# Expert tiles regrouped from 27 to 26 (96 and 32 slots in one), gate/up weights loaded in halves, shared expert moved

## The chip, the cores and the metric

One core of a Trainium2 chip. The metric is the device time of one execution in microseconds (us); smaller is better. The kernel before took 1664.55 us (median of 3 runs, 1661.73 to 1668.31).

## The reference, cut to what matters

Two layers over 256 latent tokens of width 1024: a Mamba-2 mixer, then a mixture of experts (MoE), then a Conformer convolution, then a second MoE. The MoE is where the change lies. Each token goes to 8 of 64 experts, each a SwiGLU network with a hidden width of 256, and to one shared expert of the same size:

```python
def moe_ffn(h, router_w, router_b, w_gate, w_up, w_down, s_gate, s_up, s_down):
    scores = sigmoid(h @ router_w)              # 256 x 64
    ...                                         # group-limited top 8, gates normalised to 2.5
    def expert_block(rows, e):
        xb = h[rows]
        return (silu(xb @ w_gate[e]) * (xb @ w_up[e])) @ w_down[e]
    routed = sum over experts of the weighted rows
    shared = (silu(h @ s_gate) * (h @ s_up)) @ s_down
    return routed + shared
```

All of it is float32. An expert's gate and up weights are 2 MiB (2.097 MB, 128 partitions x 4096 floats), its down weights 1 MiB (1.049 MB), so the 64 experts of a layer are 201 MB that must come from HBM, whatever the tokens do. With 256 tokens and 8 experts each, an expert has 32 tokens on average; on the reference's inputs the fullest expert beyond the first six has 92 tokens in layer 0 and 76 in layer 1.

## The kernel before, in words

`moe` runs the experts in **tiles** of 128 slots. `groups` makes the plan: experts 0 to 5 come first, in three tiles of two experts (they are loaded before the routing is known); the other 58 are ranked by their number of tokens, and the string `ORDER` says how many experts share each tile: 1 expert with 128 slots, 2 with 64 each or 4 with 32 each. That makes 27 tiles: 4 of one, 16 of two and 7 of four experts.

For each tile g, TensorE (block `pe`) does, in this order:
- the gate/up products, L1136: for each of 8 slices k of the width, one matmul of 128 rows x (slots of the expert) columns against 512 columns of weights, per expert. A float32 matmul stands as two records in the trace. The matmuls of the tile's experts go to different columns of the array (64 or 32 wide), so that they can run at the same time. Before the first, `gu_landed` of each expert is waited for; after the last, `gu_ps` is raised;
- most of the scatter of the tile before (L1113), the slot weights and the transposed placement (L1148, L1151), the gather of the next tile's tokens (L1096), a transpose of the activation (L1158), the rest of the scatter, and the turn of the gathered tokens (L1104);
- the down products, L1173, again one group of columns per expert, after a wait for `dn_landed` of each; `y_ps` is raised behind each half.

The weights lie in 6 slots for gate/up and 7 for down; expert n of the plan uses slot n % 6 and n % 7. Only SyncE (block `sp`) issues their loads, in one order written out by hand: for each tile its gate/up loads (L904), each behind a wait until `gu_ps` says that the slot's last user is through, then its down loads (L908), behind `y_ps`. Whatever waits there holds back all that follows. Slot 4 of the down weights (`dny`) holds the shared expert's down weights first, so down 4 is loaded only when `shared_done` is raised. Expert 5's gate/up slot (`gux`) holds the shared expert's gate/up weights first.

The shared expert's input products (`shared_in`, L1033) are in four parts; part 3 stands behind the gate/up products of tile 0. Its output products (`shared_out`, L1087) stand behind the gate/up products of tile 1; they start the accumulation in `pa`, to which every scatter adds.

If an expert had more tokens than slots, `overflow` would take the rest, two experts at a time.

Of the kernel before, what the change touches and what calls it, by code (L numbers as in the profile page):

```python
# [35 lines left out]
ORDER = "222422224124212241242214224"  # L36
# [99 lines left out]
def build(nc, a):  # L136

    with ExitStack() as ctx:
        c = Core(nc, ctx)
        c.gu = c.sb("gu", [P, 2 * GU_PAIR])  # L140
        c.dn = c.sb("dn", [P, 2 * DN_PAIR])
        c.x = c.sb("x", [P, TT, D])
        c.hT = c.sb("hT", [P, KD, 2 * T])
        c.cst = c.sb("cst", [P, C_N])
        c.vec = c.sb("vec", [P, V_N])
        c.rows = c.sb("rows", [P, R_N])
        c.adac = c.sb("adac", [P, 10 * KD])
# [4 lines left out]
        c.gu_landed = [[nc.alloc_semaphore(name=f"gu_landed{layer}{i}") for i in range(GU_SLOTS)] for layer in range(2)]  # L152
# [695 lines left out]
def moe_buffers(c, s, layer):  # L848
# [38 lines left out]
    c.stage_sems += m.gu_landed  # L887
# [9 lines left out]

def load_gate_up(sp, c, a, layer, n, expert):

    sp.dma_start(gate_up_slot(c, n), a["gate_up"][E * layer + expert]).then_inc(c.gu_landed[layer][n], 16)  # L900
# [19 lines left out]
def groups():  # L920

    first = {1: FIXED, 2: TOP, 4: MID}
    made = [(n, 2) for n in range(0, FIXED, 2)]
    for n in (int(x) for x in ORDER[FIXED // 2:]):
        made.append((first[n], n))
        first[n] += n
    assert (first[1], first[2], first[4]) == (TOP, MID, E)
    return made


def own_place(dve, c, m, out, at, n):

    places = c.cst[:, C_IOTA:C_IOTA + P // n].unsqueeze(1).unsqueeze(1).broadcast_to([P, TT, n, P // n])
    rank = m.rk[:, :, at].unsqueeze(3).broadcast_to([P, TT, n, P // n])
    return dve.tensor_tensor(out[:].rearrange("p t (b s) -> p t b s", b=n), places, rank, ALU.is_equal)


def moe(nc, c, a, m, layer):
# [34 lines left out]
    before = [sum(n for _, n in plan[:g]) for g in range(len(plan))]  # L973
    home = [g for g, (_, n) in enumerate(plan) for _ in range(n)]

    with nc.Block() as block:
        @block.sync
        def _(sp):
# [7 lines left out]
            load_any_gate_up(sp, a, m, layer, 4, 4, m.gu_landed[4])  # L986
            sp.wait_ge(tab_ready, 1)
            for g, (col, n) in enumerate(plan):
                if g < FIXED // 2:
                    continue  # L990
                own = range(before[g], before[g] + n)
                e = [sp.value_load(m.tab[0:1, col + i:col + i + 1], min_val=0, max_val=E - 1) for i in range(n)]
# [17 lines left out]
        def _(pe):  # L1010
# [69 lines left out]
            def shared_out():  # L1080

                pe.wait_ge(wb_ready, 1)
                pe.wait_ge(sact_ready, 1)
                for t in range(TT):
                    for h in range(2):
                        for j in range(2):
                            mm = pe.matmul(pa[:, 2 * t + h, :], sact[:, T * j + P * t:T * j + P * (t + 1)], sdw[:, j, 512 * h:512 * (h + 1)], start=j == 0, stop=False, skip_group_check=True)  # L1087
# [20 lines left out]
            def scatter(g, banks):  # L1108

                pe.wait_ge(y_lo, 2 * g + 2)  # L1110
                for t, h in banks:
                    for part in range(2):
                        mm = pe.matmul(pa[:, 2 * t + h, :], m.st[:, g % 2, P * t:P * (t + 1)], m.ys[:, part, 512 * h:512 * (h + 1)],  # L1113
                                       start=False, stop=False, skip_group_check=True)
# [6 lines left out]
            shared_in(2, range(4, KD))  # L1121
            pe.wait_ge(sgu_act, 1)
            for g, (col, n) in enumerate(plan):
                rows = [slice(P // n * i, P // n * (i + 1)) for i in range(n)]
# [22 lines left out]
                for t in range(TT):  # L1147
                    pe.matmul(pt[:, 3, T:T + 3 * n], m.sb[:, t, :], m.wb[:, t, :, col:col + n], start=t == 0, stop=t == TT - 1)  # L1148
# [30 lines left out]
        def _(act):  # L1179
# [39 lines left out]
            for g in range(last + 1):  # L1219
                act.wait_ge(gu_ps, g + 1)  # L1220
# [13 lines left out]
        def _(dve):  # L1234
# [68 lines left out]
            signal(dve, own_place(dve, c, m, m.sr, slice(*two(plan, 0)), plan[0][1]), s_ready, 1)  # L1303
            signal(dve, own_place(dve, c, m, m.sb, slice(*two(plan, 0)), plan[0][1]), sb_ready, 1)
# [21 lines left out]
            ch.link(dve.tensor_scalar(cap, rank, TOP - 0.5, 2.0, ALU.is_lt, ALU.mult))  # L1326
            ch.link(dve.scalar_tensor_tensor(out=cap, in0=rank, scalar=MID - 0.5, in1=cap, op0=ALU.is_lt, op1=ALU.add))
            ch.link(dve.tensor_scalar(over, rank, FIXED - 0.5, -2.0, ALU.is_lt, ALU.mult))
# [32 lines left out]
            for g, (col, n) in enumerate(plan):  # L1361
                if g < last:
                    dve.wait_ge(x_ps, 2 * g + 2)
                    signal(dve, own_place(dve, c, m, m.sr, slice(*two(plan, g + 1)), plan[g + 1][1]), s_ready, g + 2)
# [3 lines left out]
                for i in range(n):  # L1368
                    rows = slice(P // n * i, P // n * (i + 1))
# [12 lines left out]
                if g < last:  # L1382
                    signal(dve, own_place(dve, c, m, m.sb, slice(*two(plan, g + 1)), plan[g + 1][1]), sb_ready, g + 2)
# [6 lines left out]


def two(plan, g):
    return plan[g][0], plan[g][0] + plan[g][1]
# [526 lines left out]
```

## Time and profile before

| | |
|---|---|
| median of 3 runs | 1664.55 us |
| the profiled execution: its time / its span | 1661.83 us / 1660.0 us |
| MoE of layer 0: first gate/up product to last scatter | 498.25 to 978.0 us |
| MoE of layer 1: the same | 1165.97 to 1645.7 us |
| TensorE matmul busy | 1510.5 us (91%) |
| HBM read | 526.45 MB |
| mean granted TensorE clock | 0.968 of 2.4 GHz |

The two MoE stages are 58% of the span. A busy TensorE is not one at its peak: the ends of matmuls are modelled, and the distance from start to start says what one costs.

### The profile page before, as it was taken

The numbers are of one execution on the slowest core, as the hardware profiler recorded it, in microseconds if no ns is written. First come the engines' busy times: TensorE is split into PE (matmuls) and PEld (weight loads), VectorE is DVE, ScalarE is ACT, GpSimd is POOL, SyncE is SP. The second block draws the span as 40 slices with busy tenths as digits, with TensorE's granted clock in tenths as the row PEclk, the third lists the DMA queues.
The fourth block names the chain that finished last, engine by engine and source line by source line (L and its number), as shares of the span: only waits on it lengthen the run. The fifth ranks groups of instructions, "written<-read, shape, count | busy, mean of one in ns | idle before, by whom it ended". The sixth has DMA issues, their size and how long they took to land. (4 is left out here: it accounts for less than half of the span.)

```text
span 1660.0 us, 19883 instructions
## 1 busy us (share of the span) xinstructions
PE 1510.5 (91%) x7586; PEld 791.4 (48%) x7586; DVE 657.7 (40%) x1311; ACT 412.9 (25%) x720; POOL 3.7 (0%) x6
## 2 busy tenths in 40 slices
PE   4999999999969799999999849986979999999994
PEld 2655556566444344444434318644534444443441
DVE  2677787778162122222222227625313222222222
ACT  3333333333031122222212211033112222221221
POOL 0000000000000000000000000000000000000000
PEclk9999999999989899999999979998989999999997
DMA  9666566745257799999999928308979999999993
GB/s 376 274 247 253 222 237 251 266 178 202 89 234 306 283 426 427 424 427 424 425 426 425 425 105 333 85 15 331 374 306 417 426 424 427 424 427 424 425 427 149
DMA packets 58201, 529.89 MB, mean 319 GB/s; under 512 B 6821, under 2 KB 10341, under 8 KB 15482
## 3 DMA queue, kind: packets, MB, share of 16 engines
q1 hardware_dynamic: 58106, 528.61, 77.7%
q8 instruction: 61, 1.00, 0.2%
q14 instruction: 34, 0.28, 0.0%
HBM read 526.45 MB, written 2.14 MB: 318 GB/s over the span
## 5 line engine op out<-in xcount | busy, mean ns | idle before, releaser
L1136 PE MATMUL pt<-gu,bc 128*32 128x512 f32 (+2 forms) x1408 | 296.6, 609 | 22.7 <-DMA gu<-in_gate_up 20.4
L388 PE MATMUL pa<-hT,gu 128*128 128x512 f32 (+1 forms) x512 | 198.3, 543 | 1.9 <-ACT hT L601 1.9
L1370 DVE TENSOR_REDUCE wsl<-pt 64x1 f32<-64x3 f32 (+2 forms) x128 | 20.2, 158 | 431.2 <-PE pt L1151 428.8
L1136 PEld LDWEIGHTS pt<-gu,bc 128*32 128x32 f32 (+2 forms) x1408 | 88.6, 127 | 183.3 <-issue 153.8
L1173 PE MATMUL pt<-dn,actT 128*64 128x512 f32 (+2 forms) x592 | 161.7, 600 | 0.0
L1388 DVE TENSOR_TENSOR ys<-pt,ys 128x512 fp32r<-128x512 f32 x108 | 74.7, 692 | 178.6 <-ACT ys L1230 178.6
L1136 PE MATMUL pt<-guy,bc 128*64 128x512 f32 (+2 forms) x320 | 141.3, 594 | 3.0 <-DMA guy<-in_gate_up 3.0
L1136 PE MATMUL pt<-gux,bc 128*64 128x512 f32 (+1 forms) x320 | 143.7, 600 | 0.0
L388 PEld LDWEIGHTS pa<-hT,gu 128*128 128x128 f32 x512 | 97.1, 191 | 91.2 <-issue 87.4
L1113 PE MATMUL pa<-ys,st 128*128 128x512 f32 x432 | 130.3, 424 | 2.9 <-DVE ys L1388 2.9
L1221 ACT ACTIVATE sg<-pt 128x256 f32<-128x256 f32 x54 | 20.7, 384 | 387.9 <-PE pt L1136 387.9
L1096 PE MATMUL pt<-hr,sr 128*128 128x512 f32 x432 | 113.3, 404 | 0.0
L1230 ACT CAST ys<-pt 128x512 fp32r<-128x512 f32 x108 | 63.2, 586 | 177.7 <-PE pt L1173 177.7
L1209 ACT COPY bc<-pt 128x512 f32<-128x512 f32 x108 | 63.3, 586 | 156.7 <-PE pt L1096 156.7
L1113 PEld LDWEIGHTS pa<-ys,st 128*128 128x128 f32 x432 | 73.8, 188 | 53.7 <-issue 39.2
L1173 PE MATMUL pt<-hT,actT 128*64 128x512 f32 (+2 forms) x288 | 93.4, 627 | 0.0
L1173 PE MATMUL pt<-dny,actT 128*32 128x512 f32 (+1 forms) x144 | 71.5, 643 | 20.8 <-issue 20.7
L223 DVE SCALAR_TENSOR_TENSOR conv_out<-bc,vec,conv_out 128x512 f32<-128x512 f32 (+1 forms) x128 | 87.7, 685 | 4.5
L1136 PEld LDWEIGHTS pt<-guy,bc 128*64 128x64 f32 (+2 forms) x320 | 43.6, 139 | 86.1 <-issue 81.3
L1096 PEld LDWEIGHTS pt<-hr,sr 128*128 128x128 f32 x432 | 77.1, 188 | 14.1
L1339 DVE COPY bc<-pt 128x512 f32<-128x512 f32 x54 | 37.4, 692 | 97.3 <-PE pt L1104 97.3
L1173 PEld LDWEIGHTS pt<-dn,actT 128*64 128x64 f32 (+2 forms) x592 | 45.8, 132 | 57.9 <-issue 57.9
(335 smaller groups left out, 1718.2 us busy)
## 6 DMA issues: line engine op xcount, KB each, us to landing
gu<-in_gate_up SPq DMA_DIRECT2D x88, 2048.0 KB, 23.1
dn<-in_down SPq DMA_DIRECT2D x74, 1024.0 KB, 23.6
guy<-in_gate_up SPq DMA_DIRECT2D x20, 2048.0 KB, 22.4
gux<-in_gate_up SPq DMA_DIRECT2D x20, 2048.0 KB, 25.7
hT<-in_down SPq DMA_DIRECT2D x36, 1024.0 KB, 27.2
dn<-in_ada_rest SPq DMA_DIRECT2D x28, 1024.0 KB, 16.8
gu<-in_w_in SPq DMA_DIRECT2D x7, 3072.0 KB, 11.0
dny<-in_down SPq DMA_DIRECT2D x18, 1024.0 KB, 25.8
```

Of the source, the lines that this page charges most:

```text
L223: ins = dve.scalar_tensor_tensor(out=out, in0=at(tap), scalar=w(tap), in1=out, op0=ALU.mult, op1=ALU.add)
L388: mm = pe.matmul(out[:, 0:2 * T - t0], w[:, k, :], c.hT[:, k, t0:2 * T], start=k == 0, stop=k == KD - 1)
L1096: mm = pe.matmul(pt[:, 1 + h, :], m.sr[:, t, :], m.hr[:, part, t, 512 * h:512 * (h + 1)], start=part + t == 0, stop=part + t == 2)
L1113: mm = pe.matmul(pa[:, 2 * t + h, :], m.st[:, g % 2, P * t:P * (t + 1)], m.ys[:, part, 512 * h:512 * (h + 1)], start=False, stop=False, sk ...
L1136: mm = pe.matmul(pt[rows[i], 0, :], XT[:, k, rows[i]], m.gu[at % GU_SLOTS][:, 512 * k:512 * (k + 1)], start=k == 0, stop=k == KD - 1)
L1173: mm = pe.matmul(pt[rows[i], 3 - h, :], scaled[:, j, rows[i]], m.dn[at % DN_SLOTS][:, cols], start=j == 0, stop=j == 1)
L1209: signal(act, act.copy(X[:, 512 * h:512 * (h + 1)], pt[:, 1 + h, :]), x_sb, 2 * g + h + 1)
L1221: signal(act, act.activation(m.sg[:, 0:F], pt[:, 0, 0:F], ACT.Silu), silu_done, g + 1)
L1230: act.copy(m.ys[:, 0, 512 * h:512 * (h + 1)], pt[:, 3 - h, :]).then_inc(y_hi, 1)
L1339: signal(dve, dve.tensor_copy(XT[:, 4:8, :].rearrange("p k s -> p (k s)"), pt[:, 2, :]), xt_dve, g + 1)
L1370: dve.tensor_reduce(m.wsl[rows, :], pieces[rows, i, :], AX.X, ALU.add).then_inc(wsl_ready, 1)
L1388: dve.tensor_tensor(m.ys[:, 1, cols], pt[:, 3 - h, :], m.ys[:, 0, cols].bitcast(F32), ALU.subtract).then_inc(y_lo, 1)
```

## The change

Four things:
1. The four tiles of one expert are gone. Instead four tiles hold a large expert with 96 slots and a small one with 32 (`"3"` in `ORDER`). A class `Tile` gives each tile's experts, widths and pieces. The 96-slot expert is computed in two pieces, of 64 and 32 columns, so such a tile has three matmuls per slice: 64, 32 and 32 columns wide. There are 26 tiles: 16 of two, 6 of four, 4 of 96 + 32. The new order puts these four behind one another as tiles 20 to 23, and two tiles of four experts last.
2. Each gate/up load is split in two halves of 1 MiB (slices 0 to 3, slices 4 to 7), with a semaphore each. The products wait per half, and raise `gu_ps` per half, so that half a slot can be loaded while the other is in use.
3. `shared_in(3)` and `turn_parts` stand ahead of tile 0's products, and expert 5's loads are issued right behind the part 3, ahead of the wait for the routing table.
4. `shared_out` stands behind the gate/up products of tile 2 and no longer starts the accumulation; the first scatter does.

The diff, cut to its core:

```diff
-ORDER = "222422224124212241242214224"
+ORDER = "22242422222224222224333344"
...
+HALF = GU_PAIR // 4
+
+
+def load_gate_up_half(sp, a, m, layer, n, expert, part, landed):
+    cols = slice(HALF * part, HALF * (part + 1))
+    sp.dma_start(m.gu[n % GU_SLOTS][:, cols], a["gate_up"][ds(E * layer + expert, 1)].rearrange("e p n -> (e p) n")[:, cols]).then_inc(landed[part], 16)
...
 def groups():
 
-    first = {1: FIXED, 2: TOP, 4: MID}
-    made = [(n, 2) for n in range(0, FIXED, 2)]
+    first = {2: TOP, 4: MID}
+    made = [Tile((n, n + 1), (64, 64)) for n in range(0, FIXED, 2)]
+    one = FIXED
     for n in (int(x) for x in ORDER[FIXED // 2:]):
-        made.append((first[n], n))
-        first[n] += n
+        if n == 3:
+            made.append(Tile((one, first[4]), (96, 32)))
+            one, first[4] = one + 1, first[4] + 1
+        else:
+            made.append(Tile(tuple(range(first[n], first[n] + n)), (P // n,) * n))
+            first[n] += n
...
+class Tile:
+
+    def __init__(self, cols, width):
+        self.cols, self.width, self.n = cols, width, len(cols)
+        starts = [sum(width[:i]) for i in range(self.n)]
+        self.rows = [slice(a, a + w) for a, w in zip(starts, width)]
+        self.table = slice(cols[0], cols[-1] + 1, cols[1] - cols[0])
+        self.pieces = [(i, slice(a, min(a + 64, r.stop))) for i, r in enumerate(self.rows) for a in range(r.start, r.stop, 64)]
...
+def tile_place(dve, ch, c, m, out, tile):
+
+    if len(set(tile.width)) == 1:
+        return own_place(dve, c, m, out, tile.table, tile.n)
+    for i in range(tile.n):
+        ins = own_place(dve, c, m, out, slice(tile.cols[i], tile.cols[i] + 1), 1, tile.rows[i].start, tile.width[i])
+        if i < tile.n - 1:
+            ch.post(ins)
+    return ins
...
         @block.sync
...
-            load_any_gate_up(sp, a, m, layer, 4, 4, m.gu_landed[4])
+            for part in range(2):
+                load_gate_up_half(sp, a, m, layer, 4, 4, part, m.gu_landed[4])
+            sp.wait_ge(sgu_ps, 2)
+            for part in range(2):
+                load_gate_up_half(sp, a, m, layer, 5, 5, part, m.gu_landed[5])
+            load_down(sp, a, m, layer, 5, 5, m.dn_landed[5])
             sp.wait_ge(tab_ready, 1)
...
-                for i, at in enumerate(own):
-                    sp.wait_ge(gu_ps, home[at - GU_SLOTS] + 1)
-                    load_any_gate_up(sp, a, m, layer, at, e[i], m.gu_landed[at % GU_SLOTS])
-                    if at == FIXED + 1:
-                        sp.wait_ge(sgu_ps, 2)
-                        load_any_gate_up(sp, a, m, layer, 5, 5, m.gu_landed[5])
-                        load_down(sp, a, m, layer, 5, 5, m.dn_landed[5])
+                for pair in range(0, n, 2):
+                    for part in range(2):
+                        for i in range(pair, pair + 2):
+                            sp.wait_ge(gu_ps, 2 * home[own[i] - GU_SLOTS] + part + 1)
+                            load_gate_up_half(sp, a, m, layer, own[i], e[i], part, m.gu_landed[own[i] % GU_SLOTS])
...
             shared_in(2, range(4, KD))
+            shared_in(3)
+            turn_parts()
             pe.wait_ge(sgu_act, 1)
...
                 for k in range(KD):
-                    if g == 0 and k == 2:
-                        turn_parts()
-                    if g == 0 and k == 6:
+                    if g == 0 and k == 4:
                         tables()
-                    for i, at in enumerate(own):
-                        if k == 0:
-                            pe.wait_ge(m.gu_landed[at % GU_SLOTS], 16 * (at // GU_SLOTS) + 16)
-                        mm = pe.matmul(pt[rows[i], 0, :], XT[:, k, rows[i]], m.gu[at % GU_SLOTS][:, 512 * k:512 * (k + 1)],
+                    for at in own if k % 4 == 0 else ():
+                        pe.wait_ge(m.gu_landed[at % GU_SLOTS][k // 4], 16 * (at // GU_SLOTS) + 16)
+                    for i, rows in tile.pieces:
+                        mm = pe.matmul(pt[rows, 0, :], XT[:, k, rows], m.gu[own[i] % GU_SLOTS][:, 512 * k:512 * (k + 1)],
                                        start=k == 0, stop=k == KD - 1)
-                mm.then_inc(gu_ps, 1)
-                if g == 0:
-                    shared_in(3)
-                else:
-                    if g == 1:
-                        shared_out()
+                    if k % 4 == 3:
+                        mm.then_inc(gu_ps, 1)
+                if g == 2:
+                    shared_out()
+                if g > 0:
                     scatter(g - 1, banks[:3])
...
                     for j in range(2):
-                        for i, at in enumerate(own):
+                        for i, rows in tile.pieces:
                             cols = slice(D * j + 512 * h, D * j + 512 * (h + 1))
-                            mm = pe.matmul(pt[rows[i], 3 - h, :], scaled[:, j, rows[i]], m.dn[at % DN_SLOTS][:, cols],
+                            mm = pe.matmul(pt[rows, 3 - h, :], scaled[:, j, rows], m.dn[own[i] % DN_SLOTS][:, cols],
                                            start=j == 0, stop=j == 1)
```

The capacity that `overflow` reckons with goes from 128 to 96 slots for the four largest. The load of expert 0 to 3 in `load_gate_up` is split in the same way.

## Rows read from the trace of the kernel before

**Rows 1.** Stretches: length, busy us (instructions) of PE, PEld, DVE, ACT, POOL, granted clock, DMA share, GB/s

```profile
485.90:508.50 22.60, 20.79 (x117) 13.53 (x117) 14.13 (x54) 3.74 (x6) 0.00 (x0) 1.00 0.00 1
508.50:546.70 38.20, 37.64 (x172) 17.89 (x172) 8.99 (x19) 6.99 (x13) 0.00 (x0) 1.00 0.99 411
546.70:578.40 31.70, 20.83 (x122) 8.86 (x118) 4.15 (x9) 4.07 (x8) 0.00 (x0) 0.78 0.64 253
578.40:964.30 385.90, 372.43 (x1976) 169.85 (x1978) 95.91 (x214) 84.38 (x160) 0.00 (x0) 0.99 1.01 424
...
1129.00:1173.00 44.00, 29.93 (x170) 21.66 (x172) 27.17 (x96) 15.43 (x27) 0.00 (x0) 0.84 0.99 411
...
1244.40:1631.00 386.60, 374.42 (x1980) 170.38 (x1980) 95.91 (x214) 84.37 (x160) 0.00 (x0) 0.99 1.01 423
```

**Rows 2.** Timeline of TensorE, one tile of two experts: start, length, instructions

```profile
602.10 7.04 PE L1136 MATMUL pt<-gu,bc 128*64 128x512 f32 x32
...
614.57 3.65 PE L1173 MATMUL pt<-hT,actT 128*64 128x512 f32 x16
618.06 2.31 PE L1136 MATMUL pt<-gu,bc 128*64 128x512 f32 x10
```

**Rows 3.** Timeline of TensorE at each layer's first tiles; brackets: idle before

```profile
498.25 1.94 PE L1136 MATMUL pt<-gu,bc 128*64 128x512 f32 x8 [1.14 <-DVE bc L1339]
...
506.74 3.72 PE L1033 MATMUL pa<-hT,gux 128*128 128x256 f32 x16
...
524.74 7.13 PE L1087 MATMUL pa<-dny,bc 128*128 128x512 f32 x16
...
547.54 1.65 PE L1113 MATMUL pa<-ys,st 128*128 128x512 f32 x6
...
563.92 1.08 PE L1173 MATMUL pt<-dny,actT 128*64 128x512 f32 x1 [10.83 <-issue]
...
1230.63 1.09 PE L1173 MATMUL pt<-dny,actT 128*64 128x512 f32 x1 [9.83 <-issue]
```

**Rows 4.** Timeline of SyncE's queue: when loads are issued

```profile
548.70 0.43 SPq L908 DMA_DIRECT2D dny<-in_down  x1
...
577.32 0.88 SPq L904 DMA_DIRECT2D gu<-in_gate_up  x2
```

**Rows 5.** Timeline of TensorE and its weight loads where the matmuls' width changes

```profile
569.51 0.59 PE L1173 MATMUL pt<-hT,actT 128*64 128x512 f32 x1
570.03 0.16 PEld L1136 LDWEIGHTS pt<-gu,bc 128*32 128x32 f32 x8 [0.81 <-issue]
...
585.57 0.60 PE L1173 MATMUL pt<-dn,actT 128*32 128x512 f32 x3
586.11 0.13 PEld L1136 LDWEIGHTS pt<-guy,bc 128*64 128x64 f32 x1 [0.84 <-issue]
586.11 0.64 PE L1136 MATMUL pt<-guy,bc 128*64 128x512 f32 x1
...
586.59 0.59 PE L1136 MATMUL pt<-guy,bc 128*64 128x512 f32 x1
...
601.67 0.14 PEld L1136 LDWEIGHTS pt<-gu,bc 128*64 128x64 f32 x2 [0.28 <-issue]
...
898.76 0.62 PE L1136 MATMUL pt<-guy,bc 128*32 128x512 f32 x1
...
899.21 0.59 PE L1136 MATMUL pt<-guy,bc 128*32 128x512 f32 x1
```

**Rows 6.** Timeline of TensorE, the last tile of each layer

```profile
956.64 9.49 PE L1136 MATMUL pt<-gu,bc 128*32 128x512 f32 x58 [3.86 <-DMA gu<-in_gate_up]
966.06 1.66 PE L1113 MATMUL pa<-ys,st 128*128 128x512 f32 x6
...
975.89 2.13 PE L1113 MATMUL pa<-ys,st 128*128 128x512 f32 x8 [1.43 <-DVE ys L1388]
...
1643.62 2.11 PE L1113 MATMUL pa<-ys,st 128*128 128x512 f32 x8 [1.43 <-DVE ys L1388]
```

More of the change, by code:

```diff
@@ L151, in build @@
         c.bc_landed = [nc.alloc_semaphore(name=f"bc_landed{layer}") for layer in range(2)]
-        c.gu_landed = [[nc.alloc_semaphore(name=f"gu_landed{layer}{i}") for i in range(GU_SLOTS)] for layer in range(2)]
+        c.gu_landed = [[[nc.alloc_semaphore(name=f"gu_landed{layer}{i}{part}") for part in range(2)] for i in range(GU_SLOTS)] for layer in range(2)]
         c.const_landed = ctx.enter_context(nc.semaphore("const_landed"))
@@ L886, in moe_buffers @@
     m.gu_landed = c.gu_landed[layer]
-    c.stage_sems += m.gu_landed
+    c.stage_sems += sum(m.gu_landed, [])
     m.dn_landed = [c.sem(f"dn_landed{layer}{i}") for i in range(DN_SLOTS)]
@@ L920, in groups, with own_place @@
 def groups():
[L922 to L923 removed]
+    first = {2: TOP, 4: MID}
+    made = [Tile((n, n + 1), (64, 64)) for n in range(0, FIXED, 2)]
+    one = FIXED
     for n in (int(x) for x in ORDER[FIXED // 2:]):
[L925 to L935 removed]
+        if n == 3:
[4 more added lines that the diff above has]
+            first[n] += n
+    assert (one, first[2], first[4]) == (TOP, MID, E)
+    return made
+class Tile:
[5 more added lines that the diff above has]
+        self.pieces = [(i, slice(a, min(a + 64, r.stop))) for i, r in enumerate(self.rows) for a in range(r.start, r.stop, 64)]
+def own_place(dve, c, m, out, at, n, at0=0, width=None):
+    width = width or P // n
+    places = c.cst[:, C_IOTA:C_IOTA + width].unsqueeze(1).unsqueeze(1).broadcast_to([P, TT, n, width])
+    rank = m.rk[:, :, at].unsqueeze(3).broadcast_to([P, TT, n, width])
+    return dve.tensor_tensor(out[:, :, at0:at0 + n * width].rearrange("p t (b s) -> p t b s", b=n), places, rank, ALU.is_equal)
+def tile_place(dve, ch, c, m, out, tile):
[6 more added lines that the diff above has]
+    return ins
 def moe(nc, c, a, m, layer):
@@ L972, in moe @@
     last = len(plan) - 1
-    before = [sum(n for _, n in plan[:g]) for g in range(len(plan))]
-    home = [g for g, (_, n) in enumerate(plan) for _ in range(n)]
+    before = [sum(tile.n for tile in plan[:g]) for g in range(len(plan))]
+    home = [g for g, tile in enumerate(plan) for _ in range(tile.n)]
     with nc.Block() as block:
@@ L1086, in shared_out @@
                         for j in range(2):
-                            mm = pe.matmul(pa[:, 2 * t + h, :], sact[:, T * j + P * t:T * j + P * (t + 1)], sdw[:, j, 512 * h:512 * (h + 1)], start=j == 0, stop=False, skip_group_check=True)
+                            mm = pe.matmul(pa[:, 2 * t + h, :], sact[:, T * j + P * t:T * j + P * (t + 1)], sdw[:, j, 512 * h:512 * (h + 1)], start=False, stop=False, skip_group_check=True)
                 mm.then_inc(shared_done, 1)
@@ L1113, in scatter @@
                         mm = pe.matmul(pa[:, 2 * t + h, :], m.st[:, g % 2, P * t:P * (t + 1)], m.ys[:, part, 512 * h:512 * (h + 1)],
-                                       start=False, stop=False, skip_group_check=True)
+                                       start=g + part == 0, stop=False, skip_group_check=True)
                 return mm
@@ L1121, in _ @@
             shared_in(2, range(4, KD))
+            shared_in(3)
+            turn_parts()
             pe.wait_ge(sgu_act, 1)
-            for g, (col, n) in enumerate(plan):
-                rows = [slice(P // n * i, P // n * (i + 1)) for i in range(n)]
+            for g, tile in enumerate(plan):
+                n = tile.n
                 own = range(before[g], before[g] + n)
@@ L1147, in _ @@
                 for t in range(TT):
-                    pe.matmul(pt[:, 3, T:T + 3 * n], m.sb[:, t, :], m.wb[:, t, :, col:col + n], start=t == 0, stop=t == TT - 1)
+                    pe.matmul(pt[:, 3, T:T + 3 * n], m.sb[:, t, :], m.wb[:, t, :, tile.table], start=t == 0, stop=t == TT - 1)
                 st = pt[:, 3, 0:P].bitcast(BF16)
@@ L1302, in _ @@
             ch.link(dve.tensor_scalar(m.rk[:, :, 0:FIXED], m.rb[:, 1, :, 0:FIXED], 1.0, None, ALU.subtract))
-            signal(dve, own_place(dve, c, m, m.sr, slice(*two(plan, 0)), plan[0][1]), s_ready, 1)
-            signal(dve, own_place(dve, c, m, m.sb, slice(*two(plan, 0)), plan[0][1]), sb_ready, 1)
+            signal(dve, tile_place(dve, ch, c, m, m.sr, plan[0]), s_ready, 1)
+            signal(dve, tile_place(dve, ch, c, m, m.sb, plan[0]), sb_ready, 1)
             ch.link(dve.tensor_tensor(w, sc, sm, ALU.mult))
@@ L1360, in _ @@
             weighed = 0
-            for g, (col, n) in enumerate(plan):
+            for g, tile in enumerate(plan):
+                n = tile.n
                 if g < last:
                     dve.wait_ge(x_ps, 2 * g + 2)
-                    signal(dve, own_place(dve, c, m, m.sr, slice(*two(plan, g + 1)), plan[g + 1][1]), s_ready, g + 2)
+                    signal(dve, tile_place(dve, ch, c, m, m.sr, plan[g + 1]), s_ready, g + 2)
                 dve.wait_ge(slot_ps, g + 1)
@@ L1368, in _ @@
                 for i in range(n):
-                    rows = slice(P // n * i, P // n * (i + 1))
+                    rows = tile.rows[i]
                     dve.tensor_reduce(m.wsl[rows, :], pieces[rows, i, :], AX.X, ALU.add).then_inc(wsl_ready, 1)
@@ L1382, in _ @@
                 if g < last:
-                    signal(dve, own_place(dve, c, m, m.sb, slice(*two(plan, g + 1)), plan[g + 1][1]), sb_ready, g + 2)
+                    signal(dve, tile_place(dve, ch, c, m, m.sb, plan[g + 1]), sb_ready, g + 2)
                     take_turned(g + 1)
@@ L1389, in _ @@
                 dve.wait_ge(y_lo, 2 * g + 2)
-def two(plan, g):
-    return plan[g][0], plan[g][0] + plan[g][1]
 def overflow(nc, c, a, m, layer):
```

19 lines of the change are left out of this document (11 added, 8 removed).

## The prediction

> **What bounds the kernel now.** I read the page's slices first: in both MoE stages TensorE shows nines, and behind a ragged start the DMA row stays at 424 GB/s up to the last tile. Cut at the edges of that plateau [rows 1], it runs from 578.4 to 964.3 us and from 1244.4 to 1631.0 us. An expert is 3.146 MB, so at 424 GB/s it takes 7.42 us (gate/up 4.95, down 2.47). The experts not yet loaded when the plateau begins are 12 to 63, 52 of them: 52 x 7.42 = 385.9 us, the plateau's length. There the DMA is the bound: a layer ends at the plateau's start + 385.9 us + a tail, while TensorE keeps up. TensorE is close behind: a tile takes it 618.06 - 602.10 = 15.96 us [rows 2], of which 7.0 are gate/up and 3.5 down products; a tile of four takes 586.11 - 570.03 = 16.08 [rows 5]. So I count 16.0 for any tile of one width. Ahead of the plateau the DMA has holes: 22.6 us before the routing table is known, and 36% of the 31.7 us from 546.7 [rows 1]. The second comes from TensorE's wait for down 4: it is issued at 548.70 [rows 4], behind two gate/up loads, and TensorE stands still for 10.83 us (9.83 in layer 1) [rows 3]. The plateau begins when tile 3's gate/up products are over and SyncE can issue the loads of 12 and 13, at 577.32 [rows 4], with data 1.1 us later; in layer 1 all lies 666 us later.
>
> **The change part by part.**
>
> *Shared input first, expert 5 early.* Part 3 costs 3.56 us (506.74 to 510.3) in either place; in the new one it covers the idle 1.14 us ahead of tile 0 [rows 3]. With the split of the tables I take tile 0 as 1.3 us earlier. Expert 5's 7.4 us of loading fall into the hole before 508.5 in layer 0; in layer 1 the queue is busy until 1173 [rows 1] and they only move forward. The new wait on SyncE would hold back the table's loads only if part 3 came later than the table; it ends near 500.7, and the first loads behind the table flow at 508.5.
>
> *Shared output behind tile 2.* Its 6.6 us (524.74 to about 531.3) leave tile 1 [rows 3], so tile 1's products run from 516.4 to 523.4, the tile ends at 532.4, and tile 2's products at 539.4. Then 6.6 us of shared output to 546.0, and 5.55 us of other work (547.54 to 553.09, where the idle time of [rows 3] begins) to 551.5. Down 4 is issued at 546.0. The queue ahead of it, each load 4.95 or 2.47 us: gate/up 6 and 7 to 519.2; a hole until tile 1's first half is over (519.9) and data flow, 521.0; gate/up 8 and 9 and downs 6 to 9 to 540.8; gate/up 10 and 11 to 550.7; down 4 to 553.2. Before, the same reckoning gives 560.8 to 561.5 and TensorE started at 563.92, in layer 1 1.7 us behind it: 2.4 us for landing. So TensorE waits until 555.6: 4.1 us instead of 10.83. The down products took 570.03 - 563.92 = 6.1 us instead of 3.5, since the clock had fallen in the wait (0.78 in the stretch, [rows 1]); after a shorter wait I take 5.7, or 3.5 if it stays up. Tile 3 starts at 561.3, 8.7 us earlier. In layer 1 the queue has no hole: from 1173.0 [rows 1], expert 5 (7.4), gate/up 6 to 9 (19.8), downs 6 to 9 (9.9), gate/up 10 and 11 (9.9), down 4 (2.5) and 2.4 for landing make 1224.9, so tile 3 starts at 1230.5.
>
> *Halves.* Loads of 12 and 13 can go when tile 3 is half through its products: 3.5 us instead of 7.0. With 1.4 us to the data, the plateau begins at 561.3 + 4.9 = 566.2 and at 1235.4, 12.2 and 9.0 us earlier. The 1 MiB loads cost nothing more: in the plateau a third of the bytes already come so, at the same 424 GB/s. The added SyncE instructions (some 0.45 us each) are hidden by the queue's backlog. Slots don't hold it up before tile 20: from tile 6 on a gate/up load finds its slot free over 10 us ahead of its turn.
>
> *The 96 + 32 tiles.* This decides. Per slice such a tile has matmuls of 64, 32 and 32 columns, so that the width changes twice per slice. No row shows two widths on different columns at the same time; rows show what a change of width does. Within one width the next weights are loaded a matmul ahead: at 601.67 for the matmul of 602.10, and starts are 0.43 us apart. Where the width changes, the weights are not loaded ahead: at 586.11 together with the first matmul of the new width, 0.54 us after the last start of the old; also at 570.03, 0.52 us after 569.51 [rows 5]. The array is emptied first. The second start follows after 0.48 (586.59) or 0.45 (899.21 - 898.76). The lower bound for a slice is thus that of one width, 0.87 us (two starts); the upper one, with all three pieces behind one another, 1.99 + 0.9 = 2.9. The nearest rows are those of the change itself: the 64-wide piece alone, then both 32-wide ones together as in every tile of four, 0.54 + 0.48 + 0.52 + 0.45 = 1.99 us. I take that. Gate/up have 8 such slices, down has 4: 12 x 1.99 = 23.9 instead of 10.5, so the tile takes 29.4 us.
>
> The Trainium skill, page TensorEngine Tiling (Array Packing), section Key Properties, says that changing the tiling mode, and not just the tile, drains TensorE. By that rule widths never overlap, which again gives 29.4 us; the rows agree as far as widths on the same columns go.
>
> *Placing* (two smaller compares on VectorE for a mixed tile, 0.4 us in one before) lies beside TensorE's work: VectorE is busy a quarter of the time [rows 1].
>
> **The sum.** Tile 20 needs the 36 experts 12 to 47 and the first halves of two more: 36 x 7.42 + 4.95 + 2.4 landing = 274.5 us behind the plateau's start, 840.7. TensorE by itself would be there at 561.3 + 17 x 16.0 = 833.3, so the DMA decides. From there TensorE does: 4 x 29.4 + 16.0 (tile 24) + 7.0 + 11.9 (from the last gate/up product to the last scatter: 966.06 to 978.0 [rows 6]) = 152.5. The slots fill, and the loads run ahead of it. Layer 0 ends at 993.2 instead of 978.0: +15.2. Layer 1: 1235.4 + 274.5 + 152.5 = 1662.4 instead of 1645.7: +16.7. The profiled execution took 1661.8 us, 0.2% under the median of the runs; + 31.9 = 1693.7. I say **1694 us**.
>
> **The rivals.**
> - *The pieces overlap after all* (other side). If disjoint columns can hold different widths, a mixed tile takes 16 us, and one tile less is 16 us per layer of slack. Up to (961.7 - 840.7 - 34.9) / 4 = 21.5 us per mixed tile the DMA hides it, and the layer ends by the DMA: 566.2 + 385.9 + 2.4 + 7.2 (last down products and scatter) = 961.7, 16.3 earlier; layer 1 at 1630.9, 14.8 earlier: 1631 us. Break-even is at (978.0 - 840.7 - 34.9) / 4 = 25.6 us per mixed tile. For it: tiles of four run four narrow matmuls at once. Against: the late weight loads of [rows 5]. The same page and section of the Trainium skill says that tiles operate independently, which alone would give this rival; the other rule is the narrower one.
> - *No early gain*: down 4, issued after the shared output, lands so late that the plateau begins as before. Then + 12.2 + 9.0: 1715 us. Against: 2.5 us behind two loads that are nearly through.
> - *The 32-wide pieces don't overlap either*: 12 x 0.88 x 8 = 84 us more, 1778 us. Against: every tile of four.
> - *The change of width is cheap but not free*, near 25 us per tile: about 1660 us.
> - *It doesn't do what it says*: an expert with over 96 tokens would start the overflow pass; the fullest has 92.
>
> **How the numbers follow.** Drained mixed tiles 0.77, overlapping 0.13, no early gain 0.05, all serial 0.03, near break-even 0.02. The first case's bounds: 1.94 us per slice instead of 1.99 takes off 5; if the plateau starts so early that TensorE decides at tile 20 too, 7.4 per layer, 15: 1674. Upwards: 2.08 per slice adds 9, the down-4 wait as long as before in one layer 6: 1709. The range 1674 to 1709 is the likeliest case's own and leaves out some 0.2; the other sign stands beside it at about 1631. Faster by over 0.5% 0.13, within 0.5% (what a measurement of this kernel can tell from no change) 0.02, slower 0.85.
>
> **What would show it.** In tiles 20 to 23: weight loads of the new width that start with their matmul, starts 0.52 to 0.54 apart at each change, about 16 us of gate/up products; a last third of each layer with a DMA share well under 1. A wait of some 4 us for down 4; the plateau from about 566 and 1235 (plus the first layer's shift). I am wrong if mixed tiles take under 25 us, or if the DMA share stays at 1 to the end.

## The result, and the profile after

The changed kernel takes **1700.63 us** (median of 4 runs, 1699.04 to 1702.19) against 1663.14 us before (4 runs, 1661.53 to 1668.31): ratio 1.0226, 95% interval 1.0211 to 1.0242. It is 37 us slower; 1694 was forecast, with a range of 1674 to 1709. The profiled execution took 1699.04 us, with a span of 1697.2 us (before: 1660.0).

Read the slices of the page first:

```profile
PE   5999999999889999999899958996989999999995
...
DMA  9765766553369899999998537309989999999855
GB/s 380 294 230 221 261 253 235 228 225 150 118 257 405 345 421 421 421 421 421 421 422 322 221 152 284 89 0 396 420 359 421 421 421 421 421 420 422 331 211 210
```

In each MoE stage the DMA still has its plateau, now at 421 GB/s, but it ends early: the last three slices of a stage fall to 322, 221 and 152 GB/s in layer 0, and to 331, 211 and 210 in layer 1 (the last of each three reaches past the stage's end). TensorE's row shows nines there. The bound changes hands. The windows have the numbers: from the start of the plateau to tile 20, over the four mixed tiles, from tile 24 to the end of layer 0, and over the four mixed tiles of layer 1 (stretch, length, busy us of PE, PEld, DVE, ACT and POOL with their instructions, granted clock, DMA share, GB/s):

```profile
567.00:843.30 276.30, 267.28 (x1466) 121.82 (x1459) 71.50 (x162) 62.75 (x119) 0.00 (x0) 0.99 1.01 421
843.30:960.00 116.70, 116.48 (x408) 32.11 (x412) 16.40 (x42) 14.17 (x27) 0.00 (x0) 1.00 0.82 333
960.00:995.50 35.50, 31.69 (x248) 13.05 (x240) 8.07 (x20) 6.21 (x12) 0.00 (x0) 1.00 0.58 238
...
1530.80:1647.60 116.80, 116.57 (x412) 32.20 (x416) 16.42 (x42) 14.17 (x27) 0.00 (x0) 1.00 0.82 333
```

Over the four mixed tiles TensorE is busy 116.48 of 116.7 us (116.57 of 116.8 in layer 1), while the DMA share is 0.82 in both. Before, the DMA ran at 424 GB/s to the end of the last loads [rows 1].

TensorE's timeline shows the tiles (start, length, instructions, idle before; tile 0, tile 1, shared output, the wait for down 4, tile 3, then tiles 20 to 25):

```profile
499.23 3.65 PE L1177 MATMUL pt<-gu,bc 128*64 128x512 f32 x16
...
514.51 7.04 PE L1177 MATMUL pt<-gu,bc 128*64 128x512 f32 x32
...
537.42 7.13 PE L1125 MATMUL pa<-dny,bc 128*128 128x512 f32 x16
...
554.50 1.08 PE L1213 MATMUL pt<-dny,actT 128*64 128x512 f32 x1 [4.66 <-issue]
...
560.86 7.07 PE L1177 MATMUL pt<-gu,bc 128*32 128x512 f32 x64
...
843.31 15.92 PE L1177 MATMUL pt<-gu,bc 128*64 128x512 f32 x48 [1.34 <-DMA gu<-in_gate_up]
859.16 1.66 PE L1154 MATMUL pa<-ys,st 128*128 128x512 f32 x6
...
872.60 15.95 PE L1177 MATMUL pt<-gu,bc 128*64 128x512 f32 x48
...
893.97 8.01 PE L1213 MATMUL pt<-dn,actT 128*64 128x512 f32 x24
...
931.22 15.95 PE L1177 MATMUL pt<-gu,bc 128*64 128x512 f32 x48
...
976.33 7.05 PE L1177 MATMUL pt<-gu,bc 128*32 128x512 f32 x64
...
993.09 2.10 PE L1154 MATMUL pa<-ys,st 128*128 128x512 f32 x8 [1.43 <-DVE ys L1429]
...
1243.03 1.08 PE L1213 MATMUL pt<-dny,actT 128*64 128x512 f32 x1 [5.13 <-issue]
...
1248.17 7.07 PE L1177 MATMUL pt<-gu,bc 128*32 128x512 f32 x64
...
1530.83 15.92 PE L1177 MATMUL pt<-gu,bc 128*64 128x512 f32 x48 [1.34 <-DMA gu<-in_gate_up]
...
1680.63 2.10 PE L1154 MATMUL pa<-ys,st 128*128 128x512 f32 x8 [1.43 <-DVE ys L1429]
```

In a tile of one width the gate/up products take 7.05 us, in a mixed one 15.95; the down products take 8.01 there, and 3.65 before [rows 2]. A mixed tile takes 872.60 - 843.31 = 29.3 us. Only tile 20 starts behind a wait for a load (1.34 us); the later ones start at once, so no load holds them back.

One slice of the tile at 901.9, with its weight loads:

```profile
901.91 0.19 PEld L1177 LDWEIGHTS pt<-guy,bc 128*64 128x64 f32 x2 [0.84 <-issue]
901.91 1.62 PE L1177 MATMUL pt<-guy,bc 128*64 128x512 f32 x3
902.91 0.11 PEld L1177 LDWEIGHTS pt<-guy,bc 128*32 128x32 f32 x1 [0.81 <-issue]
902.92 0.11 PEld L1177 LDWEIGHTS pt<-gux,bc 128*32 128x32 f32 x1
902.92 0.62 PE L1177 MATMUL pt<-gux,bc 128*32 128x512 f32 x1
903.37 0.59 PE L1177 MATMUL pt<-guy,bc 128*32 128x512 f32 x1
...
903.89 0.19 PEld L1177 LDWEIGHTS pt<-guy,bc 128*64 128x64 f32 x2 [0.84 <-issue]
```

From one slice to the next it is 903.89 - 901.91 = 1.98 us. (The row of three matmuls runs together the two of 64 columns and the first of 32.) At each change of width the weight load starts with its matmul, after 0.81 to 0.84 us of idle time, as in [rows 5]; the two 32-wide pieces start together (902.9, and again 903.37), but neither is there beside the 64-wide one.

SyncE's queue (gate/up loads of tile 3, the load of down 4, gate/up loads of tile 5, the first of which are experts 12 and 13):

```profile
506.53 16.05 SPq L903 DMA_DIRECT2D gu<-in_gate_up  x8
...
544.59 0.34 SPq L917 DMA_DIRECT2D dny<-in_down  x1
...
564.71 5.30 SPq L903 DMA_DIRECT2D gu<-in_gate_up  x6
```

Down 4 is issued 4.1 us earlier than before and the next experts' gate/up 12.6 us earlier [rows 4]; the profiled execution reaches the layer itself 1.95 us earlier (484.84 against 486.79), so 2.2 and 10.7 us are the change's. That head start is there, and the last third gives it back and more.

For the experiments I use, beside the times, the length of the two MoE layers inside each profile: from the start of the first `rbf,tub` matmul to the end of the last scatter, which is free of what differs ahead of the layer. Before they are 491.2 and 491.2 us (sum 982.4), after 510.4 and 509.8 (1020.2, +37.7). Each is read from one profile per kernel.

### The profile page after: what moved, and what is told of

It reads as the page before. It is cut to its first block and busy times, and to the rows that moved or that the text cites. A ratio compares the mean times of both kernels' runs of the same rounds, so it can differ in the third digit from the quotient of the medians.

```text
span 1697.2 us, 20593 instructions
## 1 busy us (share of the span) xinstructions
PE 1569.2 (92%) x7718; PEld 774.6 (46%) x7718; DVE 652.0 (38%) x1313; ACT 405.9 (24%) x706; POOL 3.7 (0%) x6
## 5 line engine op out<-in xcount | busy, mean ns | idle before, releaser
L1177 PE MATMUL pt<-gu,bc 128*32 128x512 f32 (+1 forms) x1504 | 312.0, 602 | 10.8 <-DMA gux<-in_gate_up 8.0
L1177 PEld LDWEIGHTS pt<-gu,bc 128*32 128x32 f32 (+1 forms) x1504 | 81.6, 122 | 223.1 <-issue 222.9
L1213 PE MATMUL pt<-dn,actT 128*64 128x512 f32 (+1 forms) x624 | 171.6, 599 | 0.8 <-DMA hT<-in_down 0.8
L1177 PE MATMUL pt<-guy,bc 128*64 128x512 f32 (+1 forms) x352 | 163.1, 609 | 4.2 <-DMA gux<-in_gate_up 4.2
L1177 PE MATMUL pt<-gux,bc 128*64 128x512 f32 (+1 forms) x320 | 148.0, 608 | 0.0
L1154 PE MATMUL pa<-ys,st 128*128 128x512 f32 x416 | 123.2, 418 | 2.9 <-DVE ys L1429 2.9
L1213 PE MATMUL pt<-hT,actT 128*64 128x512 f32 (+1 forms) x320 | 116.4, 615 | 0.0
L1177 PEld LDWEIGHTS pt<-guy,bc 128*64 128x64 f32 (+1 forms) x352 | 42.7, 131 | 105.7 <-issue 105.7
L1213 PE MATMUL pt<-dny,actT 128*64 128x512 f32 (+1 forms) x144 | 70.9, 631 | 9.9 <-issue 9.8
L1213 PEld LDWEIGHTS pt<-dn,actT 128*64 128x64 f32 (+1 forms) x624 | 42.0, 124 | 73.6 <-issue 73.6
## 6 DMA issues: line engine op xcount, KB each, us to landing
dn<-in_ada_rest SPq DMA_DIRECT2D x28, 1024.0 KB, 16.7
```

What stands on the lines that cost most here:

```text
L1177: mm = pe.matmul(pt[rows, 0, :], XT[:, k, rows], m.gu[own[i] % GU_SLOTS][:, 512 * k:512 * (k + 1)], start=k == 0, stop=k == KD - 1)
L1213: mm = pe.matmul(pt[rows, 3 - h, :], scaled[:, j, rows], m.dn[own[i] % DN_SLOTS][:, cols], start=j == 0, stop=j == 1)
```

## The experiments

Each kernel ran beside the kernel before. The first four were made from the changed kernel; the last four from the first of them, called m32. Beside the first four the kernel before took 1660.77 us. The last four ran on another chip than m32, and the kernel before took 1663.08 us there: with m32 their ratios (m32: 0.9906) and layer lengths are compared, not their times.

**1. Three pieces of 32.** The same plan, loads and order, but the 96-slot expert is cut in three pieces of 32 columns instead of 64 + 32, so a mixed tile issues four narrow matmuls per slice, as a tile of four does.

```
-        self.pieces = [(i, slice(a, min(a + 64, r.stop))) for i, r in enumerate(self.rows) for a in range(r.start, r.stop, 64)]
+        step = 64 if len(set(width)) == 1 else 32
+        self.pieces = [(i, slice(a, min(a + step, r.stop))) for i, r in enumerate(self.rows) for a in range(r.start, r.stop, step)]
```

> The kernel after with one edit: the 96-slot expert of a mixed tile is computed in three pieces of 32 columns instead of 64 + 32, so that all four pieces of the tile have one width and a tile never changes its width within a product. Theory (widths on different columns never run together, each change empties the array): a mixed tile falls from the 29.3 us of the trace to 16.0, the DMA decides again from tile 20 on; at its start (843.3 us) 114.7 us of loads are outstanding and 7.2 us of TensorE follow, so layer 0 ends near 965 instead of 995 and the whole takes about 1641 us, under the 1663 us of before. Rival (the time comes from the third piece or from putting 96 slots and 32 slots in one tile, with more weight loads and a longer placement on VectorE): four pieces cost as much as three or more, about 1700 us or above.

Measured: 1645.38 us, ratio 0.9906 (0.9890 to 0.9923); layers 481.8 + 481.8 = 963.6. TensorE's timeline from tile 20's gate/up products to the last scatter of layer 0, and the window of the four mixed tiles above:

```profile
844.08 3.64 PE L1178 MATMUL pt<-gu,bc 128*32 128x512 f32 x32 [1.04 <-DMA gu<-in_gate_up]
...
861.57 7.05 PE L1178 MATMUL pt<-gu,bc 128*32 128x512 f32 x64
...
893.41 7.05 PE L1178 MATMUL pt<-gu,bc 128*32 128x512 f32 x64
...
944.97 9.15 PE L1178 MATMUL pt<-gu,bc 128*32 128x512 f32 x64 [11.29 <-DMA gu<-in_gate_up]
...
966.35 2.11 PE L1155 MATMUL pa<-ys,st 128*128 128x512 f32 x8 [1.43 <-DVE ys L1430]
```

```profile
843.30:960.00 116.70, 94.43 (x712) 40.28 (x716) 23.75 (x60) 19.60 (x38) 0.00 (x0) 0.92 0.98 408
```

The mixed tile's gate/up products are back at 7.05 us although there are more matmuls, two such tiles take 893.41 - 861.57 = 31.8 us, and the DMA is the bound again (share 0.98; the last tile waits 11.29 us for its load). So one expression was worth 55 us by the medians (56.6 us in the layers), and the two widths in one tile are the cause, not the plan, the halves or the order. The time is 4 us above the 1641 expected: layer 0 ends at 968.5 us and not near 965; the profiled execution had reached that layer 1.8 us later than the changed kernel's (486.67 against 484.84), and the rest of the difference is not assigned.

**2. Grouped by width.** Still 64 + 32 + 32, but in each half first the four slices of the 64-wide piece, then the four of both 32-wide ones: 8 changes of width per mixed tile (gate/up and down) instead of 24.

```
-                for k in range(KD):
...
-                    for i, rows in tile.pieces:
+                for part in range(2):
...
+                    for group in tile.groups:
+                        for k in range(4 * part, 4 * part + 4):
+                            for i, rows in group:
```

> The kernel after, with the pieces of a mixed tile in another order: within each half of gate/up first the 64-wide piece for its four slices, then both 32-wide pieces for them; the same per half of down. The same matmuls, but 8 changes of width in a tile's products instead of 24. Theory (different widths never overlap, and a change costs 0.15 us of emptying on top): the widths still stand behind one another, only 16 x 0.15 = 2.4 us per mixed tile are saved, 27 instead of 29.3 us; 8 tiles make 19 us, about 1682 us. Rival (widths do overlap, and it is the change itself that costs (1.99 - 0.87) / 2 = 0.56 us): 16 + 8 x 0.56 = 20.5 us per mixed tile, which the DMA hides: about 1641 us.

Measured: 1685.25 us, ratio 1.0141 (1.0124 to 1.0158). The gate/up products of tile 21:

```profile
873.12 14.34 PE L1181 MATMUL pt<-gu,bc 128*64 128x512 f32 x48
```

14.34 us instead of 15.95, and a mixed tile takes 27.2 us from start to start instead of 29.3. I estimate from this that the price has two parts. Eight slices of a 64-wide piece and then of a pair of 32-wide ones, never side by side, are 8 x (0.87 + 0.87) = 13.9 us (0.87 is an eighth of a uniform tile's 7 us); the 16 changes of the ungrouped order add 2.0 us (0.13 each), the 4 changes of the grouped one 0.4. What costs is not the change of width so much as that two widths don't run together. That is read from the changed kernel's trace, where they alternate; in the grouped order pieces of two widths follow each other only at the changes, so by itself this run prices the changes. Neither of the two orders tried mends the loss.

**3. Spread out.** The changed kernel with the four mixed tiles as tiles 4, 7, 10 and 13, where the DMA is the bound, instead of at the end.

```
-ORDER = "22242422222224222224333344"
+ORDER = "22243243243243222222222244"
```

> The kernel after with only the order of the tiles changed: the four mixed tiles come early, each behind a tile of four experts (order 2224324324324322222222244 with 26 tiles) instead of tiles 20 to 23. Theory: a mixed tile stays at 29.3 us, but it now stands where the DMA needs the time (a tile of four wants 29.9 us of loads), so TensorE never waits for the DMA at tile 20 and works through from tile 3: 560.9 + 18 x 16.05 + 4 x 29.3 + 18.9 = 985.9 instead of 995.2, the same in layer 1: about 1682 us, still slower than before. If TensorE were not the bound in the last third, the order would not matter: 1700 us.

Measured: 1682.29 us, ratio 1.0132 (1.0114 to 1.0149); layers 500.2 and 499.6.

```profile
567.00:820.00 253.00, 252.38 (x1240) 93.36 (x1234) 53.23 (x128) 46.66 (x89) 0.00 (x0) 1.00 1.00 410
```

TensorE has no idle time left (252.38 of 253 us) and the DMA falls to 410 GB/s: the extra 53 us of TensorE's work are now paid through the whole layer. Placed late, the 9.0 us that TensorE idles ahead of tile 20 (276.30 - 267.28 in the window of the changed kernel) come on top: the layer of 510.4 us shows it, 10.2 longer. Spread out, the layer is still 9.0 us longer than before, 2.3 us for each mixed tile, so a mixed tile would have to take some 27 us to break even (an estimate; the prediction had 25.6 for the late place). As TensorE has hardly any idle time left in this order, I expect no place that makes 29.3 us pay; only these two were run.

**4. The old plan.** 27 tiles with 128-wide single experts and the old order; the halves, the shared expert's input and output and expert 5 as in the change.

```
-ORDER = "22242422222224222224333344"
+ORDER = "222422224124212241242214224"
-        if n == 3:
-            made.append(Tile((one, first[4]), (96, 32)))
+        if n == 1:
+            made.append(Tile((one,), (P,)))
+            one += 1
...
-        self.pieces = [(i, slice(a, min(a + 64, r.stop))) for i, r in enumerate(self.rows) for a in range(r.start, r.stop, 64)]
+        self.pieces = list(enumerate(self.rows))
...
```

> The kernel after with the old plan of 27 tiles (four tiles of one expert with 128 slots, the old order) and all its other parts (halves, shared input first, expert 5 early, shared output behind tile 2). Theory: the other parts bring the plateau of the DMA forward by 12 and 9 us and shorten the tail, TensorE keeps up (560.9 + 23 x 16.0 + 18.9 = 948 against the DMA's 965): about 1641 to 1645 us, 1.1 to 1.3% under before; the whole loss then lies in the mixed tiles. Rival (the other parts gain nothing because down 4 comes late or the halves slow the DMA): 1660 to 1665 us.

Measured: 1651.43 us, ratio 0.9941 (0.9925 to 0.9958); layers 483.9 and 484.2, together 4.5 us more than in m32. The stretch from 90 to 100 us behind the start of layer 0, in this run and then in m32, whose layer starts 2.0 us earlier:

```profile
578.70:588.70 10.00, 10.00 (x56) 3.86 (x49) 1.89 (x4) 0.98 (x3) 0.00 (x0) 1.00 0.95 360
```

```profile
576.67:586.67 10.00, 10.00 (x56) 3.85 (x49) 1.92 (x4) 0.97 (x2) 0.00 (x0) 1.00 1.01 419
```

Without its mixed tiles the change is thus a gain: 9 us by the medians. My expectation of 1641 to 1645 was too low. In that stretch the loads run at 360 GB/s instead of 419, which is worth some 1.4 us of loading; from 120 to 330 us behind the layer's start both kernels have 421 GB/s. So the DMA's stream does not begin as cleanly in the old plan, and I had taken it to be the bound throughout. That is 1.4 of the 2.1 us in layer 0; the rest is not assigned. The run changes the number of tiles and their order together, so it doesn't tell which of them costs. Twenty-six tiles in the new order are the better plan, by 4.5 us, if each has one width.

**5. The shared output back behind tile 1** (m32, with that one part undone):

```
...
-                if g == 2:
+                if g == 1:
                     shared_out()
```

(The lines left out let it start the accumulation again.)

> m32 with the shared output put back behind the gate/up products of tile 1, where it starts the accumulation, as before. In m32 down 4 is late by 4.6 us. Theory (the place of the shared output is worth the part of the wait for down 4 that its 6.6 us now fill): tile 2 starts 6.6 us later, down 4 is issued right behind gate/up 10 and 11, lands near 558.2, TensorE waits some 6.7 us in place of 4.6, and tile 3 starts 2.8 us later in each layer; the plateau moves with it: 1645 + 6 = 1651 us. Rival (moving it gains nothing, since TensorE does the same work in both places): 1645 us, or faster, as down 4 is issued earlier.

Measured: 1651.55 us, ratio 0.9934 (0.9912 to 0.9955); layers 485.1 and 484.5, +6.0 us against m32.

```profile
559.10 1.08 PE L1213 MATMUL pt<-dny,actT 128*64 128x512 f32 x1 [7.25 <-issue]
```

The wait for down 4 grows from 4.57 us to 7.25, and tile 3 starts at 564.95 instead of 561.51: that is layer 0's 3.3 us. The place of the shared output is confirmed by the layers, at the size expected; by the ratios alone it would be open, as the intervals touch (m32: 0.9890 to 0.9923).

**6. Whole loads** (m32, with 2 MiB gate/up loads and one wait each):

```
-                    for part in range(2):
-                        for i in range(pair, pair + 2):
-                            sp.wait_ge(gu_ps, 2 * home[own[i] - GU_SLOTS] + part + 1)
-                            load_gate_up_half(sp, a, m, layer, own[i], e[i], part, m.gu_landed[own[i] % GU_SLOTS])
+                for i in range(n):
+                    sp.wait_ge(gu_ps, 2 * home[own[i] - GU_SLOTS] + 2)
+                    load_any_gate_up(sp, a, m, layer, own[i], e[i], m.gu_landed[own[i] % GU_SLOTS][0])
...
```

> m32 with every gate/up weight loaded in one transfer of 2 MiB again, issued when the slot's whole product is over and waited for ahead of slice 0. Theory: per layer the chain to down 4 grows by 3.5 us, the plateau starts 3.5 us later still behind tile 3, the last products start with the last whole load (4.4 us more tail), and the plateau runs at 424 instead of 421 GB/s (2.7 us less): + 8.7 us per layer, about 1662 us, the time of before. Rival (halves only cost bandwidth, since the DMA is saturated and does not care when a slot comes free): 1645 - 5 = 1640 us.

Measured: 1657.88 us, ratio 0.9972 (0.9962 to 0.9983); layers 488.7 and 488.3, +13.4 us.

```profile
561.03 1.09 PE L1209 MATMUL pt<-dny,actT 128*64 128x512 f32 x1 [7.91 <-issue]
...
954.95 10.01 PE L1173 MATMUL pt<-gu,bc 128*32 128x512 f32 x64 [13.50 <-DMA gu<-in_gate_up]
```

```profile
600.00:820.00 220.00, 211.88 (x1116) 96.86 (x1110) 55.16 (x123) 47.98 (x91) 0.00 (x0) 0.98 1.01 425
```

Of the parts undone one at a time, the halves are worth most. Tile 3 starts at 566.55 and the load behind it goes out at 573.84, in m32 at 561.51 and 565.36; this execution reached the layer 1.45 us later, so 3.6 and 7.0 us are the edit's. But there is a second reading in the window: whole loads flow at 425 GB/s. The kernel before has 425 in the same 220 us, the changed one and m32 421. So whole loads lose at the start and win back 1% of the plateau. The expectation of 1662 had such a gain in it; it asked for 8.7 us more per layer, and 6.9 and 6.5 came. In layer 0, 1.5 us of the difference lie in the last tile's down products, which took 3.6 us here and 5.1 in m32.

**7. Shared input and expert 5 back in their old places** (m32):

```
-            sp.wait_ge(sgu_ps, 2)
-            for part in range(2):
-                load_gate_up_half(sp, a, m, layer, 5, 5, part, m.gu_landed[5])
-            load_down(sp, a, m, layer, 5, 5, m.dn_landed[5])
...
+                    if g == FIXED // 2 and pair == 0:
+                        sp.wait_ge(sgu_ps, 2)
...
+                        load_down(sp, a, m, layer, 5, 5, m.dn_landed[5])
...
-            shared_in(3)
...
+                if g == 0:
+                    shared_in(3)
```

(`turn_parts` and `tables` go back to slices 2 and 6 of tile 0 with them.)

> m32 with part 3 of the shared input back behind tile 0's products and expert 5's loads back behind the loads of 6 and 7. Theory: in layer 0 expert 5's 7.4 us of loads leave the hole ahead of the table and push down 4 back by some 5 us, TensorE is 1.3 us later at tile 1; in layer 1, where there is no hole, almost nothing: about 1651 us, all of it in layer 0 but 1 us. Rival (the loads find another hole, in front of tile 1's first half): 1646 us.

Measured: 1655.96 us, ratio 0.9960 (0.9947 to 0.9972); layers 487.6 and 487.8, +11.8 us.

```profile
562.23 1.09 PE L1217 MATMUL pt<-dny,actT 128*64 128x512 f32 x1 [8.41 <-issue]
...
1227.23 1.09 PE L1217 MATMUL pt<-dny,actT 128*64 128x512 f32 x1 [8.60 <-issue]
```

SyncE's queue where the loads that hang on the table begin in its layer 1, and the windows around them:

```profile
1173.44 2.08 SPq L903 DMA_DIRECT2D gu<-in_gate_up  x4
```

```profile
1165.00:1170.00 5.00, 5.00 (x35) 1.95 (x32) 1.53 (x8) 1.01 (x1) 0.00 (x0) 1.00 1.01 421
1170.00:1173.40 3.40, 3.40 (x24) 1.78 (x21) 1.75 (x5) 0.38 (x1) 0.00 (x0) 1.00 0.20 77
1173.40:1175.00 1.60, 1.60 (x10) 1.39 (x9) 0.00 (x0) 0.00 (x0) 0.00 (x0) 1.00 0.47 87
```

I missed by 5 us: I had said that layer 1 would hardly feel it, since its queue has a backlog. Layer 1's wait for down 4 is 8.60 us, as long as layer 0's (in m32 it is 5.25). The backlog ends just ahead of the table: from 1170.0 to 1173.4 the DMA share is 0.20, with a hole of some 4 us up to the first new data. In m32 expert 5's 7.4 us of loading lie in that place and cover it: its DMA share is 1.01 or more from 1160 to 1175 us. The prediction's "they only move forward" has the same slip; it did no harm there, since its sum for layer 1 had no hole in the queue, and the changed kernel has none.

**8. Halves only where something waits for them** (m32): the loads of tiles 0 to 5 and of the last two stay halves, those of tiles 6 to 23 are whole.

```
+def halved(g, last):
+    return g < 6 or g > last - 2
...
+                for i in () if halved(g, last) else range(n):
+                    sp.wait_ge(gu_ps, 2 * home[own[i] - GU_SLOTS] + 2)
+                    load_any_gate_up(sp, a, m, layer, own[i], e[i], m.gu_landed[own[i] % GU_SLOTS][0])
-                for pair in range(0, n, 2):
+                for pair in range(0, n, 2) if halved(g, last) else ():
...
```

> m32 with halves only where a wait hangs on them (tiles 0 to 5 and the last two) and whole gate/up loads for tiles 6 to 23. Theory: the plateau's start and the tail stay as in m32, and its middle runs at 424 instead of 421 GB/s: 0.7% of some 270 us per layer, about 4 us in all: 1641 us, the fastest. Rival (the lower rate of m32's plateau does not come from the size of the loads, or the later release of a slot holds the queue back): 1645 us or more.

Measured: **1641.74 us**, ratio 0.9876 (0.9854 to 0.9899), layers 479.5 and 480.9.

```profile
570.00:820.00 250.00, 245.04 (x1316) 113.18 (x1314) 65.55 (x147) 57.49 (x109) 0.00 (x0) 1.00 1.01 425
```

The plateau is at 425 GB/s and the early start is kept; the layers are together 3.1 us shorter than m32's. It has the lowest ratio of all, 21 us under the kernel before on the same chip. Its interval just overlaps that of m32 (0.9890 to 0.9923), so that it beats m32 rests on the rate and the layer lengths of one profile each.

The parts don't add up: from m32's 963.6 us, undoing one costs 6.0, 13.4, 11.8 or 4.5 us (experiments 5, 6, 7, 4), 35.7 in all, while m32 is only 18.9 us below the kernel before. Three of the four act on one thing, the wait for down 4 (experiments 5 to 7 show it grow); that each shortens it only as far as the others let it is my explanation, and not shown, as no run undoes two together.

## Why the prediction was right, and where it was off

Set beside each other, layer by layer (us; predicted, then measured):

| | layer 0 | layer 1 |
|---|---|---|
| layer start to tile 3 | 74.5, 76.0 | 76.0, 75.3 |
| tile 3 to tile 20 | 279.4, 282.45 | 279.4, 282.66 |
| tile 20 to the end | 152.5, 151.9 | 152.5, 151.9 |
| layer against before | +15.2, +19.1 | +16.7, +18.6 |

The layer starts at 484.84 and 1172.90 (486.79 and 1154.52 before); the last row is the sum of the others less the 491.2 us of before.

- **The mixed tiles: right, in mechanism and size.** 29.4 us foretold, 29.3 measured; slices 1.99 and 1.98. Experiment 1 shows the cause (55 us back from the width alone), experiment 2 splits it. The rows of a change on the same columns priced one on different columns well. The Trainium skill (TensorEngine Tiling (Array Packing), Key Properties) says that a change of tiling mode, and not just of tile, drains TensorE. The slice of 1.98 us and experiment 1 agree with that for widths on disjoint columns. The same section's rule that tiles operate independently held here within one width only (four 32-wide pieces: 7.05 us for eight slices). The rival that the pieces overlap (1631 us) is out.
- **Who bounds at tile 20: right.** TensorE waits 1.34 us for a load there, then for none before the end. The early start is real too: down 4's wait is 4.66 and 5.13 us, 4.1 said for layer 0, instead of 10.83 and 9.83.
- **The halves "cost nothing more": wrong, the step that failed.** I argued that a third of the bytes already came in 1 MiB loads at 424 GB/s. With all of them so the rate is 421 over a stretch of 276 us: 0.7% or 2.0 us per layer, of the 3.1 and 3.3 us that the second line of the table is late. Experiments 6 and 8 give the rate back with whole loads (425). The other 1.1 and 1.3 us I can't assign. What in a half costs is open: a down load is 1 MiB too, but one unbroken stretch of HBM, while a half takes 8 KiB of each 16 KiB row; size, number and layout of the loads were not varied apart.
- **The wait for down 4 in layer 0: 1.5 us too short.** The load landed 0.9 us later than reckoned, and the down products behind it took 560.86 - 554.50 = 6.36 us instead of the 5.7 that I took. The granted clock over the wait and over these products:

```profile
549.80:554.50 4.70, 0.04 (x2) 0.04 (x1) 0.69 (x1) 0.28 (x1) 0.00 (x0) 0.87 1.02 418
554.50:560.80 6.30, 6.30 (x16) 1.89 (x16) 0.69 (x1) 0.59 (x1) 0.00 (x0) 0.55 0.25 101
560.90:567.80 6.90, 6.90 (x66) 1.93 (x64) 1.11 (x2) 0.59 (x1) 0.00 (x0) 1.00 0.75 240
```

  With an idle time half as long as before, the clock falls to the lower of its two levels all the same: 0.55 of full speed over those products. The shorter wait did not spare the slow stretch behind it (6.36 us; 6.1 before). In layer 1, where the table's first line is 0.7 us the other way, they took 5.14 us behind a wait of 5.13, and 5.56 before.
- **Outside the layers**, the profiled execution reaches layer 0 1.95 us earlier and takes 1.2 us longer between the layers. The causes of both are open.

In sum: +31.9 predicted, +37.2 in the spans. Of the 5.3 us between them 3.9 and 1.9 lie in the two layers, and -0.5 outside. The stated range was wide enough for both misses.

## What to carry to other kernels

In these runs (float32, pieces of 64 and 32 columns) matmuls of different widths didn't share TensorE's array in time, even on columns that were free. So cut a wide and a narrow operand into pieces of one width, and the mixed tile costs what a uniform one does (15.9 us here). Count a tile's time by the widths in it before its place in the order; where DMA and TensorE are within a few per cent of each other, a slow tile has no cheap place. Split a load only where something waits for its first half: here it cost 1% of a saturated stream.

## What I had not expected

- Gate/up loads in halves of 1 MiB instead of whole ones of 2 took 1% off a saturated stream: 421 against 425 GB/s over the same 220 to 250 us (changed kernel and m32 against experiments 6 and 8).
- A change of width by itself is cheap, 0.10 to 0.13 us by the estimate of experiment 2; it is the lost overlap that makes 24 of them, with the pieces between, cost 13 us per tile.
- In m32 TensorE's clock was 1.00 over the wait of 4.57 us and still 0.67 over the products behind it:

```profile
551.60:556.20 4.60, 0.06 (x1) 0.00 (x0) 0.69 (x1) 0.30 (x1) 0.00 (x0) 1.00 1.03 421
556.20:561.40 5.20, 5.17 (x16) 1.76 (x16) 0.69 (x1) 0.59 (x1) 0.00 (x0) 0.67 0.34 138
```

  A cost of the wait that stands outside the wait; it has to be looked for in the rows after it.
